# A two-layer decoder step on one core: the depthwise convolution of prompt and sample in lanes on VectorE, with the last two channel blocks partly on TensorE

## The edit

1. Prompt and samples are convolved together on VectorE. ScalarE copies the `u` of one block into a window `u_win` whose rows are 40 lanes wide: the prompt is cut into 32 lanes of 8 tokens, the samples are 8 lanes of 8 tokens, and each lane has its 30 past values ahead of it (`lay_window`: one copy of 38x32 and one of 38x8 elements, three slots). A tap is then one contiguous read of 320 elements. GpSimd's convolution goes; it keeps the sums of blocks 0 to 13. SiLU undoes the order, through `sq`.
2. On VectorE the last 5 taps of a group's two blocks stand behind the next group's GLU. The loops over the groups are written out on VectorE and ScalarE.
3. The last group of `pw1` is loaded and multiplied in two halves of four units, one channel block each.
4. TensorE takes 8 taps of block 14 and 20 taps of block 15 as products with diagonal matrices, which ScalarE makes from `ident` (`lay_diags`); VectorE adds the PSUM bank (`tail_join`).
5. TensorE sums blocks 14 and 15 and their squares itself, on top of `accA` and `accB`; ScalarE squares the mean.
6. The new `u` of samples and prompt are turned together, behind the sums; ScalarE's copies of them lie between the preparations of `pw2`.

The core of the diff, in the order GpSimd, ScalarE, VectorE, TensorE (`sample_conv` on GpSimd is gone):

```diff
+            for c in range(C - 2):
+                conv_sums(c)
...
+            def lay_window(c):
+                if c >= WSLOTS:
+                    act.wait_ge(conv_step, conv_done(c - WSLOTS))
+                grid = u_win[:, c % WSLOTS, :].rearrange("p (t l) -> p t l", l=LANES)
+                past = bass.AP(tensor=u_prm, offset=c * (TAIL + TP), ap=[[C * (TAIL + TP), P], [1, WIN], [L, TP // L]])
+                s.activation(grid[:, :, 0:TP // L], past, ACT.Copy)
+                s.activation(grid[:, :, TP // L:LANES], u_smp[:, c, :, :].rearrange("p b t -> p t b"),
+                             ACT.Copy).then_inc(u_laid, 1)
...
+            def lay_diags():
+                for i in range(2):
+                    for d, j in tail_taps(i):
+                        s.activation(diag(d), ident[:, :], ACT.Copy, scale=vec("w_dw", C - 2 + i + j * C)).then_inc(diag_ready, 1)
...
-            with act.Fori(1, p.groups - 1) as w:
-                window(p, w, split, {0: [lambda: glu(w - 1)], p.units: [lambda: conv_squares(w - 1)]})
+            for w in range(1, p.groups):
+                glu(w - 1)
+                lay_windows(w - 1)
+                if w > 1:
+                    conv_squares(w - 2)
+                if w == p.groups - 2:
+                    lay_diags()
...
-            def conv_taps(local, group, taps, last=False):
+            def conv_taps(local, taps):
                 if taps[0] == 0:
-                    dve.wait_ge(banks_read, group + 1)
+                    dve.wait_ge(u_laid, 2 * local + 2)
...
+                        out, u = branch[:, c, :], u_win[:, c % WSLOTS, j * LANES:j * LANES + T]
...
+            LATE = 5
+            def conv_group(local):
+                if local:
+                    conv_taps(local - 1, range(0, W - LATE))
+                glu_in_part(local, local)
+                glu_out_part(local)
+                if local:
+                    conv_taps(local - 1, range(W - LATE, W))
...
+            def conv_tail():
+                g = C // 2 - 1
+                conv_taps(g - 1, range(0, W - LATE))
+                tail_glu_in(0)
+                conv_taps(g - 1, range(W - LATE, W - LATE + 1))
+                tail_glu_out(0)
+                conv_taps(g - 1, range(W - LATE + 1, W))
+                taps = W - PE_TAPS[0]
+                for j in range(2):
+                    tail_tap(0, j)
+                tail_glu_in(1)
+                for j in range(2, 5):
+                    tail_tap(0, j)
+                tail_glu_out(1)
+                for j in range(5, taps):
+                    tail_tap(0, j)
+                for j in range(W - PE_TAPS[1]):
+                    tail_tap(1, j)
+                tail_join(0)
+                tail_join(1)
...
+            for i in range(2):
+                c = C - 2 + i
+                pe.wait_ge(u_laid, c + 1)
+                for d, j in tail_taps(i):
+                    ins = mm(PS[:, i, 0:T], diag(d), u_win[:, c % WSLOTS, j * LANES:j * LANES + T],
+                             start=j == W - PE_TAPS[i], stop=j == W - 1, skip_group_check=True)
+                ins.then_inc(tail_mm, 1)
```

More of the change, by code:

```diff
@@ L362, in _ @@
                     first = 1
-                with sp.Fori(first, p.groups // per) as it:
+                with sp.Fori(first, p.groups // per - (p.name == "pw1")) as it:
                     for r in range(per):
@@ L366, in _ @@
                             load(p, it * per + r, j, r * p.units + j, it * (per * p.units) + (p.unit0 + r * p.units + j))
+                if p.name == "pw1":
+                    for j in range(p.units):
+                        load(p, "tail", j, j, UNSPLIT - p.units + j)
             for k in range(C // 4):
@@ L429, in _ @@
             g.memset(accB[:, :], 0.0).then_inc(conv_sum, 1)
[L430 to L470, removed]
@@ new lines, in _ @@
+            lay_window(C - 2)
+            for j in range(2):
+                split(p, 0, j, p.unit0 + j)
+            conv_squares(first.groups - 2)
+            glu_one(1)
+            act.wait_ge(banks_read, first.groups)
+            lay_window(C - 1)
+            for b in range(B):
+                s.activation(u_new[:, :, b * L:(b + 1) * L], u_smp[:, :, b, TAIL:TAIL + L], ACT.Copy)
+            s.activation(u_new[:, :, TS:TS + TAIL], u_prm[:, :, TP:TP + TAIL], ACT.Copy).then_inc(u_packed, 1)
@@ L710, in _, with split_third @@
+            def split_third():
+                act.wait_ge(tail_mm, 2)
+                split(p, 0, 2, p.unit0 + 2)
             before = preps("pw2")
-            before[0] = [lambda: glu(first.groups - 1), lambda: conv_squares(first.groups - 2), u_copies,
-                         lambda: conv_squares(first.groups - 1), ln_root] + before[0]
+            before[0] = before[0] + [split_third]
+            for k in range(C // 4):
+                before[k + 1] = before[k + 1] + [lambda k=k: u_copy(k)]
@@ new lines, in _ @@
+            p = ph["pw2"]
+            pe.wait_ge(banks_read, p.group0 - 1)
+            pe.wait_ge(diag_ready, sum(PE_TAPS))
+            for i in range(2):
+                c = C - 2 + i
+                pe.wait_ge(u_laid, c + 1)
[3 more added lines that the diff above has]
+                ins.then_inc(tail_mm, 1)
@@ L1433, in _ @@
[L1433 to L1438 removed]
+            for k in range(C // 4):
+                for i in range(4):
+                    ins = turn(PS[0:TS + TAIL, 4 + k, i * P:(i + 1) * P], u_new[:, 4 * k + i, :], ident[:, :])
+                ins.then_inc(u_turned, 1)
@@ L1440, in ffn @@
+            group(p, 0, prep_windows("pw2"))
+            pe.wait_ge(u_copied, C // 4)
+            with pe.Fori(1, p.groups) as g:
+                group(p, g)
             def ffn(l, no):
```

248 lines of the change are left out of this document (153 added, 95 removed).

## What the kernel has to compute

```python
def conv_mixer(x, past_u, w_pw1, b_pw1, w_dw, b_dw, ln_g, ln_b, w_pw2, b_pw2):
    a, g = jnp.split(_dense(x, w_pw1) + b_pw1, 2, axis=-1)
    u = a * jax.nn.sigmoid(g)
    u_full = jnp.concatenate([past_u, u], axis=1)          # past_u: the last 30 u
    y = lax.conv_general_dilated(u_full, w_dw[:, None, :], (1,), 'VALID',
        dimension_numbers=('NWC', 'WIO', 'NWC'), feature_group_count=D_MODEL) + b_dw
    y = jax.nn.silu(layer_norm(y, ln_g, ln_b))
    return _dense(y, w_pw2) + b_pw2, u_full[:, -30:]
```

## Baseline

| | |
|---|---|
| median of 3 runs | 3132.92 us (3129.46 to 3135.32) |
| profiled execution | 3133.55 us, span 3132.1 us |
| busy, share of the span | PE 94%, DVE 52%, ACT 33%, POOL 11% |
| mean granted TensorE clock | 0.972 of full speed |
| TensorE's first product of `pw1` / of `pw2` | 38.7 us / 436.2 us |

### Profiler output for the unedited kernel

How to read it: one execution, slowest core, us unless ns; L and a number is a source line. 1 busy time by engine, 2 the same in 40 slices (tenths; PEclk the granted TensorE clock), 3 DMA queues, 4 the chain that set the end, 5 groups by cost and what they waited for, 6 DMA issues and landing times.

```text
span 3132.1 us, 50780 instructions
## 1 busy us (share of the span) xinstructions
PE 2935.1 (94%) x18494; PEld 2773.5 (89%) x18494; DVE 1613.3 (52%) x2077; ACT 1023.5 (33%) x1214; POOL 352.2 (11%) x649
## 2 busy tenths in 40 slices
PE   7998349899999999999899999998999999999997
PEld 4775239899999999999688888998999999999997
DVE  1899974744443344444645454455644433344444
ACT  2000134533333333333423223344433333333333
POOL 2888840000000000000000000000000000000000
PEclk9999669999999999999899999999999999999999
DMA  5433214354444444444334353543444444444442
GB/s 157 123 121 95 66 54 148 110 162 147 147 152 150 148 149 148 152 148 149 100 103 139 114 157 106 167 135 128 146 150 148 150 151 148 148 150 151 147 149 93
DMA packets 370467, 423.28 MB, mean 135 GB/s; under 512 B 27035, under 2 KB 298115, under 8 KB 370019
## 3 DMA queue, kind: packets, MB, share of 16 engines
q1 hardware_dynamic: 363680, 399.61, 40.3%
q0 software_dynamic: 5744, 22.21, 2.4%
q10 hardware_dynamic: 960, 0.38, 0.1%
HBM read 409.22 MB, written 14.31 MB: 135 GB/s over the span
## 4 chain that ended last, share of the span: by engine, by line
PE 83%; POOL 6%; DVE 5%; issue 3%; ACT 1%; DMA 1%; ACTq 0%; POOLq 0%; DVEq 0%; SPq 0%
PE PS L1306 26%; PE PS L1307 25%; PE PS L1308 25%; POOL y_pair L456 3%; POOL prod L453 3%; DVE branch L933 2%; PE PS L1304 1%; PE PS L1516 1%; PE PS L1533 1%; DVE lo L838 1%; PE PS L1510 0%; DMA vrows<-in_mlstm_g_norm 0%; PE PS L1339 0%; DMA x_rows<-in_x_sample 0%; PE PS L1471 0%
## 5 line engine op out<-in xcount | busy, mean ns | idle before, releaser
L838 DVE TENSOR_TENSOR lo<-raw,hi 128x1024 fp32r<-128x1024 f32 x688 | 842.8, 1226 | 1141.2 <-ACT hi L557 1141.2
L1306 PE MATMUL PS<-xh,hi 128*128 128x320 f32 x4096 | 1279.1, 312 | 56.3 <-issue 35.9
L1307 PE MATMUL PS<-xl,hi 128*128 128x320 f32 x4096 | 1271.3, 310 | 0.0
L1308 PE MATMUL PS<-xh,lo 128*128 128x320 f32 x4096 | 1270.7, 310 | 0.0
L557 ACT ACTIVATE hi<-raw 128x1024 fp32r<-128x1024 f32 x688 | 725.5, 1058 | 1188.5 <-PE PS L1308 1188.5
L1306 PEld LDWEIGHTS PS<-xh,hi 128*128 128x128 f32 x4096 | 774.1, 189 | 74.9 <-issue 48.9
L1307 PEld LDWEIGHTS PS<-xl,hi 128*128 128x128 f32 x4096 | 774.4, 189 | 0.0
L1308 PEld LDWEIGHTS PS<-xh,lo 128*128 128x128 f32 x4096 | 774.1, 189 | 0.0
L1306 PE MATMUL PS<-hh,hi 128*128 128x320 f32 x1408 | 435.1, 309 | 0.0
L1307 PE MATMUL PS<-hl,hi 128*128 128x320 f32 x1408 | 435.1, 309 | 0.0
L1308 PE MATMUL PS<-hh,lo 128*128 128x320 f32 x1408 | 435.1, 309 | 0.0
(11 more groups left out here) (262 smaller groups left out, 1309.9 us busy)
## 6 DMA issues: line engine op xcount, KB each, us to landing
raw<-in_ffn_w_gate SPq DMA_DIRECT2D x352, 256.0 KB, 2.9
raw<-in_ffn_w_up SPq DMA_DIRECT2D x352, 256.0 KB, 3.0
raw<-in_ffn_w_down SPq DMA_DIRECT2D x352, 256.0 KB, 3.3
raw<-in_conv_w_pw SPq DMA_DIRECT2D x192, 256.0 KB, 2.9
raw<-in_mlstm_w_v SPq DMA_DIRECT2D x64, 256.0 KB, 3.1
raw<-in_mlstm_w_out SPq DMA_DIRECT2D x64, 256.0 KB, 3.3
raw<-in_mlstm_w_q SPq DMA_DIRECT2D x64, 128.0 KB, 2.2
raw<-in_mlstm_w_k SPq DMA_DIRECT2D x64, 128.0 KB, 2.3
```

The source lines that it names most:

```text
L838: v.tensor_tensor(lo[:, slot, :, :], raw[:, slot, :, :], hi[:, slot, :, :].bitcast(F32), ALU.subtract).then_inc(lo_done, 1)
L1306: mm(out, hi[:, slot, kk, cols], rhs_hi[:, k, :], start=begin, stop=False, skip_group_check=True)
L1307: mm(out, hi[:, slot, kk, cols], rhs_lo[:, k, :], start=False, stop=False, skip_group_check=True)
L1308: ins = mm(out, lo[:, slot, kk, cols], rhs_hi[:, k, :], start=False, stop=end, skip_group_check=True)
```

## On the chip

The edit saved 1.8% of the run time.

The changed kernel took 3075.11 us (median of 4 runs, 3074.62 to 3079.8), the kernel before in the same comparison 3131.22: a ratio of 0.9824, with a 95% interval of 0.9812 to 0.9837. The forecast was 3069 in a range of 3055 to 3088. The profiled execution took 3074.62 us with a span of 3073.1.

A forecast was written before the change was run, and what follows sets the result against it. VectorE was taken to bound `pw1`, its taps stretched by GpSimd's reads. `pw2` starting at 371.9 instead of 436.2 saves 64.3 us, taking the profiled 3133.55 to 3069.2; forecast 3069, range 3055 to 3088.

The forecast's parts named there:

- VectorE bounds `pw1`, and GpSimd's work stretches its taps: `pw1` loop: VectorE's period 35.9 us against TensorE's 34.5; 320-column taps 0.465 each, each GpSimd add costing 0.61.
- The rival that taps would stay slow: Taps in `pw1`: 0.635 us at 320 columns even without GpSimd's convolution, kernel 3143; chance 0.05.
- An add costs its whole length: Rival on GpSimd's adds beside the taps: each costs 0.9 us instead of 0.61, kernel 3077; chance 0.10.
- A window of 1.46 us: ScalarE's two copies laying one block's window: 1.46 us for 1216 and 304 elements, nothing extra for the step.
- the windows are dear: Rival on ScalarE's windows: twice the price each, with SiLU's stepped writes 16 us more, kernel 3085; chance 0.24.
- SiLU's 4 us: Within the dear-windows rival: SiLU writing at a step of 8 costs 0.5 us in each of eight `pw2` preparations.
- The sum from there: From the GLU of block 12 at 294.2 us, through last taps, tail, joins and layer norm, to `pw2` at 371.9.
- The products with diagonals at nothing: Tail: TensorE's 28 diagonal products end near 353 us beside VectorE's taps, so they cost nothing.
- the cover: VectorE's tail taps up to 360 us, hiding the diagonal products; without it products end at 364, joins 4 late.
- TensorE's sums: Layer norm: sums of block 15 and its square at 0.50 clock, 1.44 us each, two overlapping some 2.5.
- From `pw2` on as before: The stretch from the first product of `pw2` to the end stays as long as before, 2696 us.
- TensorE as the bound, 3056: Rival in `pw1`: adds cost taps little, VectorE's period 33.5 falls under TensorE's 34.5, 13 us less; chance 0.13.

The follow-up runs named there:

- the kernel before with a quiet GpSimd: The kernel before, with GpSimd's 31 products and sums of the samples left out and its four adds kept: 3066.53 us in one run.
- the run without the step: The changed kernel with both window copies reading the same number of elements in contiguous runs: 3062.78 us, ratio 0.9781.
- the fourth slot: The changed kernel with a fourth window slot and seven late taps in place of five: 3062.22 us, ratio 0.9789.

## Review

### Why the prediction was right, and where it was off

- *VectorE bounds `pw1`, and GpSimd's work stretches its taps*: shown. Taps of 320 came 0.463 us apart (forecast 0.465), an add cost 0.61 (0.61), and the kernel before with a quiet GpSimd shows the cause by itself. The rival that taps would stay slow is out: 0.40 in its loop.
- *An add costs its whole length*: not in the changed kernel. Its adds last 0.86 to 1.23 us, and the four of a group cost 0.61 each. Of all the adds in the runs, one beside VectorE's split of weights took 1.67, and two took 22.6 and cost nothing while they waited. The Trainium skill (SBUF — State Buffer, "Who interferes with whom") has the two engines exclude each other, and an add that waits for the end of the taps shows such an exclusion. By the Trainium skill the one of two such instructions that issues second is blocked for the whole of the first; the measured 0.61 is less than an add, and 22.6 is far more than a tap.
- *A window of 1.46 us*: the step that failed, by its size. It measured 2.94, the upper bound of twice, because each element is read at a step of 8 or 38. It added 1.55 to the wait for the second window (2.65 for 1.1) in each of six groups. The period became 37.05 in place of 35.9 and the GLU of block 12 came at 300.27 in place of 294.2.
- *The rival "the windows are dear"* was right in the mechanism and in the price of a window: 2.9 and 6 x 1.46 make 11.7 us, and the run without the step won 11.0. Its 3085 was too high because it stood on the same sum, whose other terms were 4.8 us too long: without the step `pw2` started at 367.11, not at 371.9. Part of that is GLU 0, which ended at 85.2 and not at 87.5 (its table load stands ahead of it, at 79.60, where ScalarE waits anyway; I had not counted that), and part the period, 35.55 and not 35.9. SiLU's 4 us came to 3.0, and did not show in the total either.
- *The sum from there*: taps of the last group 37.03 (35.9), late taps and GLU 6.01 (6.2), the tail 22.82 (23.6), joins to the root 3.66 (3.5), root to the first product 8.28 (8.5). The GLU of block 12 was 6.1 late; with 1.1 more for the last group and 1.0 less for the rest, `pw2` starts 6.2 late, at 378.07 for 371.9.
- *The products with diagonals at nothing*: right for the total, but they ended at 365.2, not 353, and 0.9 us ahead of the joins. Two things ate the cover: the windows were late (342.9 and 352.65, not 334.1 and 342.2), and the clock fell twice:

```profile
338.00:344.00 6.00, 1.10 (x2) 0.84 (x3) 5.96 (x15) 4.84 (x5) 0.00 (x0) 0.50 0.00 0
344.00:349.00 5.00, 4.89 (x15) 2.98 (x13) 4.93 (x8) 1.82 (x4) 3.77 (x4) 0.82 0.00 0
349.00:353.00 4.00, 0.35 (x1) 0.35 (x2) 3.79 (x8) 3.43 (x5) 0.45 (x1) 0.96 0.00 0
353.00:359.00 6.00, 6.00 (x17) 3.96 (x17) 5.64 (x11) 1.72 (x8) 0.00 (x0) 0.74 0.00 0
359.00:365.00 6.00, 6.00 (x24) 4.25 (x23) 5.68 (x11) 0.00 (x0) 0.00 (x0) 1.00 0.00 0
```

  These windows of the changed kernel (columns as in the earlier trace rows; the clock is the third number from the end) show it at half behind the idle 22.86 us, at full from about 346, and partly at half again behind an idle stretch of only 3.76.
- *TensorE's sums*: I had them at half clock, 1.44 each; behind the diagonals they start 0.54 apart. ScalarE's square of the mean gave some of it back (VectorE waits 0.71 for it).
- *From `pw2` on as before*: 2695.0 us for 2695.9, but by two differences that cancel, and that is luck. SiLU's writes at a step of 8 make the first group 3.0 us longer (shown by the run without them). Against it stands the stretch in the mLSTM: 48.89 us in the profiled execution of the kernel before and 45.69 in that of the changed kernel, a difference that the same program shows between two executions as well.
- *TensorE as the bound, 3056*: not here. The adds cost what I had said, so the rival's reason did not hold. With the fourth slot the last two periods are TensorE's 34.46 and the GLU of block 12 comes at 286.02, the time that the rival gave, by another way.

In all: 64.3 us were forecast from `pw1` and the tail, and 58.2 came. The window's step cost 11.0 that the sum did not have, and its other terms were 4.8 too long. That the total came within 6 us of 3069 owes something to luck: these two errors partly cancel, and the two differences behind `pw2` cancel each other.

### What to carry to other kernels

When two engines run side by side, price the fast one from a stretch where the other is idle: the kernel before lost some 60 us to what GpSimd did to VectorE's taps, and silencing GpSimd alone won 63. Look at the step of every access before costing it by the element: a step of 16 bytes took a ScalarE copy of 256 elements from 0.31 to 0.57 us. If such a copy must stay, give it room; here one slot and two late taps more hid all of it. TensorE, idle just ahead of sums on the critical path, is worth some work there, if only for its clock: 1.7 us here.

### What the runs showed of the hardware

- ScalarE and VectorE, reading 256 fp32 elements: 0.31 and 0.33 us in order, 0.33 and 0.34 at step 2, 0.57 and 0.55 at step 4, 0.56 and 0.52 at step 8. Writes at a step pay too: on ScalarE 0.45 at step 4.
- A GpSimd add of 0.9 us beside VectorE's taps either gets in and costs VectorE 0.61, or stays for 22.6 us, until 0.7 us behind VectorE's last tap, and costs the taps nothing; both happened in one execution, with the same instructions in each group. What decides between the two is open.
- With the loops written out, ScalarE's table load of 1.28 us at the sigmoid of each group is gone: VectorE's wait for the sigmoid was 0.63 us in the change and 3.04 before.
- The same stretch of the mLSTM took 45.7 us at a granted clock of 0.97 in some executions and 48.9 at 0.90 in others, with the same program.
